# A two-layer trunk: the first strip's loads, squares and sums, and the place of a head's second mean

### Which function is being tuned?

```python
def _rmsnorm(x, g):
    y = x * lax.rsqrt(jnp.mean(x * x, axis=-1, keepdims=True) + NORM_EPS)
    return y * g

# layer 0: attention mixer; its projection is w_in_mix (21 strips of 256 columns here)
h = _rmsnorm(x, gn[0]);  z = h @ w_in_mix;  q, k = _rope(z[...], pos), _rope(z[...], pos)
x = x + _rmsnorm(attention(q, k, v, caches) @ w_out_mix, gn[1])
x = x + _rmsnorm(_mlp(_rmsnorm(x, gn[2]), w_ff1, w_ff2), gn[3])
# layer 1: retention mixer, 4 heads; o is [tokens, head, 512]
mu = jnp.mean(o, axis=-1, keepdims=True)
var = jnp.mean(jnp.square(o - mu), axis=-1, keepdims=True)
o = (o - mu) * lax.rsqrt(var + GN_EPS)
y = jax.nn.silu(gate) * o.reshape(N, L, RET_V);  y @ w_out_ret      # then norms and MLP again
```

### What was edited?

The first strip is loaded ahead of `x`, in two halves with a semaphore each; `x` follows in two halves, then strip 1 and the matrices. ScalarE rounds strip 0 first, then `x`, then strip 1, then squares four tiles at a time into `y`; VectorE splits strip 0 first and adds the squares in three operations (GpSimd has no part in it). Rounding and splitting of strip 2 move ahead of the root and its reciprocal. The mean stands behind the second tile of strip 1's product. In the retention stage a head's second mean moves from the end of one strip to the middle of the next, into bank 4; the keys' transposes wait for the centring instead of the root; the next head's first state read waits for the root; VectorE's scaling moves one step back, behind the decay.

```diff
@@ -312,7 +312,7 @@
         sq_sum, ms_done, rms_done, rs_done = map(sem, ("sq_sum", "ms_done", "rms_done", "rs_done"))
-        t_done, x_done, xsq_done, xacc = map(sem, ("t_done", "x_done", "xsq_done", "xacc"))
+        t_done, x_done = map(sem, ("t_done", "x_done"))
         rope_mul, rope_out, trigR_done, kz_done, sel_done = map(
@@ -330,6 +330,7 @@
         half_round, half_split = sem("half_round"), sem("half_split")
+        half_landed, x_landed2, x0_sum, xsq0 = map(sem, ("half_landed", "x_landed2", "x0_sum", "xsq0"))
         half_used, sq_half, xsq2, x_sum = map(sem, ("half_used", "sq_half", "xsq2", "x_sum"))
@@ -374,10 +375,14 @@
             sp.dma_start(col[:, :], cols).then_inc(cols_in, 16)
-            sp.dma_start(x[:, :, :], x_in).then_inc(x_landed, 16)
-            sp.dma_start(raw[:, 0, :], wst[MIX_ORDER[0]]).then_inc(w_landed[0], 16)
+            for c, arrived in ((slice(0, HALF_STRIP), half_landed), (slice(HALF_STRIP, KT * SC), w_landed[0])):
+                sp.dma_start(raw[:, 0, c], wst[MIX_ORDER[0]][:, c]).then_inc(arrived, 16)
+            for c, arrived in ((slice(0, KT // 2), x_landed), (slice(KT // 2, KT), x_landed2)):
+                sp.dma_start(x[:, c, :], x_in[:, c, :]).then_inc(arrived, 16)
+            sp.dma_start(raw[:, 1, :], wst[MIX_ORDER[1]]).then_inc(w_landed[1], 16)
             sp.dma_start(mat[:, :, :], mats).then_inc(mats_in, 16)
-            for s in range(1, RAWS):
+            for s in range(2, RAWS):
                 sp.dma_start(raw[:, s, :], wst[MIX_ORDER[s]]).then_inc(w_landed[s], 16)
@@ -490,18 +495,6 @@
         def _(pool):
-            def sum_squares(b):
-                for k in range(KT):
-                    pool.wait_ge(xsq_done, KT * b + k + 1)
-                    if k == 0:
-                        nc.gpsimd.tensor_copy(sumsq[:, :], sq[:, 0, :]).then_inc(xacc, 1)
-                    else:
-                        pool.wait_ge(xacc, KT * b + k)
-                        nc.gpsimd.tensor_tensor(sumsq[:, :], sumsq[:, :], sq[:, k % 2, :], ALU.add).then_inc(xacc, 1)
-            sum_squares(0)
@@ -571,22 +564,27 @@
-            def first_product(b, s, out):
-                if b == 0:
-                    pe.wait_ge(half_split, 1)
-                else:
-                    pe.wait_ge(l_split, s + 1)
+            def first_product(out):
+                pe.wait_ge(half_split, 1)
                 for k in range(KT):
-                    if b == 0 and k == KT // 2:
+                    if k == KT // 2:
                         pe.wait_ge(l_split, 1)
-                    pe.wait_ge(hx_split, KT * b + k + 1)
+                    pe.wait_ge(hx_split, k + 1)
                     for m in range(2):
-                        mm = tile_product(s, out, hH, hL, m, k)
+                        mm = tile_product(0, out, hH, hL, m, k)
                 mm.then_inc(strip_used, 1)
-                if b == 0:
-                    pe.wait_ge(mats_in, 16)
-                mean_square(mean_d, sumsq[:, :], xacc, KT * (b + 1))
+            def second_product(out):
+                pe.wait_ge(l_split, 2)
+                for m in range(2):
+                    for k in range(KT):
+                        mm = tile_product(1, out, hH, hL, m, k)
+                        if (m, k) == (0, 1):
+                            pe.wait_ge(mats_in, 16)
+                            mean_square(mean_d, sumsq[:, :], x0_sum, 3)
+                mm.then_inc(strip_used, 1)
@@ -636,7 +634,9 @@
                 if p == 0:
-                    first_product(0, p, G(j))
+                    first_product(G(j))
+                elif p == 1:
+                    second_product(G(j))
                 else:
@@ -934,7 +934,7 @@
                 if h:
-                    pe.wait_ge(gn_rms, h)
+                    pe.wait_ge(centred, h)
                 for z in range(2):
@@ -1014,7 +1014,7 @@
                     if h:
-                        pe.wait_ge(os_copied, h)
+                        pe.wait_ge(gn_rms, h)
                 for q in range(4):
@@ -1040,13 +1040,15 @@
                 pe.wait_ge(o_summed, 2 * h + e + 1)
-                nc.tensor.matmul(banks[:, 5, 0:T], mean_v, (oc_sb[:, 2, :], o_sb[:, 0, :])[e], start=True,
+                nc.tensor.matmul(banks[:, 5 - e, 0:T], mean_v, (oc_sb[:, 2, :], o_sb[:, 0, :])[e], start=True,
                                  stop=True).then_inc(gn_mean, 1)
                 i = 3 * (p - HEAD_AT[h]) + j
+                if p - 5 in HEAD_AT and j == 0:
+                    mean(HEAD_AT.index(p - 5), 1)
                 if i == 0:
@@ -1084,8 +1086,6 @@
                     mean(h, 0)
-                if i == 14:
-                    mean(h, 1)
@@ -1146,15 +1146,6 @@
-            def pre_norm_first():
-                for k in range(KT):
-                    if k == KT // 2:
-                        round_strip(1, 1)
-                    if k >= 2:
-                        act.wait_ge(xacc, k - 1)
-                    nc.scalar.activation(sq[:, k % 2, :], x[:, k, :], ACT.Square).then_inc(xsq_done, 1)
-                root(0)
@@ -1224,17 +1215,22 @@
             load_sqrt(0)
+            for arrived, done, c in ((half_landed, half_round, slice(0, HALF_STRIP)),
+                                     (w_landed[0], h_round, slice(HALF_STRIP, KT * SC))):
+                act.wait_ge(arrived, 16)
+                nc.scalar.activation(wH[:, 0, c], raw[:, 0, c], ACT.Copy).then_inc(done, 1)
             act.wait_ge(cols_in, 16)
-            act.wait_ge(x_landed, 16)
             nc.scalar.activation(rms[:, 0:1], col[:, 0:1], ACT.Copy).then_inc(relu_sq, 1)
             for k in range(KT):
+                if k % (KT // 2) == 0:
+                    act.wait_ge(x_landed2 if k else x_landed, 16)
                 round_x(k, 0, 0)
-            act.wait_ge(w_landed[0], 16)
-            for sem_, c in ((half_round, slice(0, HALF_STRIP)), (h_round, slice(HALF_STRIP, KT * SC))):
-                nc.scalar.activation(wH[:, 0, c], raw[:, 0, c], ACT.Copy).then_inc(sem_, 1)
-            pre_norm_first()
+            round_strip(1, 1)
+            for c in (slice(0, KT // 2), slice(KT // 2, KT)):
+                nc.scalar.activation(y[:, c, :], x[:, c, :], ACT.Square).then_inc(xsq0, 1)
+            round_strip(SPL, SPL)
+            root(0)
@@ -1251,7 +1247,7 @@
             for p in range(S_MIXOUT):
-                if p + SPL < S_MIXOUT:
+                if 0 < p < S_MIXOUT - SPL:
                     round_strip(p + SPL, p + SPL)
@@ -1416,7 +1412,7 @@
                 act.wait_ge(gn_mean, 2 * (h + 1))
-                nc.scalar.activation(rms[:, :], banks[:, 5, 0:T], ACT.Sqrt, bias=gn_eps).then_inc(gn_rms, 1)
+                nc.scalar.activation(rms[:, :], banks[:, 4, 0:T], ACT.Sqrt, bias=gn_eps).then_inc(gn_rms, 1)
@@ -1429,6 +1425,8 @@
                     round_y(GATE_AT.index(p))
+                if p - 5 in HEAD_AT and j == 0:
+                    head_root(HEAD_AT.index(p - 5))
                 if i == 0:
@@ -1444,8 +1442,6 @@
                     square(h)
-                if i == 14:
-                    head_root(h)
@@ -1556,7 +1552,7 @@
                 nc.vector.tensor_tensor(acc[:, :, :], src, both(trigR[:, 1, :]), ALU.mult).then_inc(g_dve, 1)
-                if s is not None:
+                if at is not None:
                     split_strip(s + SPL, at + SPL)
@@ -1592,20 +1588,27 @@
                 dve.wait_ge(first, count)
+            for ready, c, done in ((half_round, slice(0, HALF_STRIP), half_split), (h_round, slice(HALF_STRIP, KT * SC), l_split)):
+                dve.wait_ge(ready, 1)
+                nc.vector.tensor_tensor(wL[:, 0, c], raw[:, 0, c], wH[:, 0, c].bitcast(F32), ALU.subtract).then_inc(done, 1)
             dve.wait_ge(cols_in, 16)
                 split_x(0, k, 0, 0)
-            for ready, c, done in ((half_round, slice(0, HALF_STRIP), half_split), (h_round, slice(HALF_STRIP, KT * SC), l_split)):
-                dve.wait_ge(ready, 1)
-                nc.vector.tensor_tensor(wL[:, 0, c], raw[:, 0, c], wH[:, 0, c].bitcast(F32), ALU.subtract).then_inc(done, 1)
             split_strip(1, 1)
+            dve.wait_ge(xsq0, 2)
+            for n, out in ((4, y[:, 0:4, :]), (2, y[:, 0:2, :]), (1, sumsq.unsqueeze(1))):
+                if n < 4:
+                    dve.wait_ge(x0_sum, 2 - n // 2)
+                nc.vector.tensor_tensor(out, y[:, 0:n, :], y[:, n:2 * n, :], ALU.add).then_inc(x0_sum, 1)
+            split_strip(SPL, SPL)
             pre_norm(0)
             def rope(p, rj, to, t0):
-                rotate(p, USER[p], USER[p], rj, lambda z: to[:, t0 + z:t0 + z + 1, :], p)
+                rotate(p, USER[p], USER[p], rj, lambda z: to[:, t0 + z:t0 + z + 1, :], p if p else None)
@@ -1883,14 +1886,14 @@
                     pad_low(h)
-                if p - 5 in HEAD_AT and j == 0:
-                    scale(HEAD_AT.index(p - 5))
                 if p in GATE_AT and j == 0:
                     decay(h)
```

(2 more changed lines are left out.)

### What did one profiled run look like?

How to read it: one execution, slowest core, us unless ns; L and a number is a source line. 1 busy time by engine, 2 the same in 40 slices (tenths; PEclk the granted TensorE clock), 3 DMA queues, 4 the chain that set the end, 5 groups by cost and what they waited for, 6 DMA issues and landing times.

```text
span 1075.1 us, 17317 instructions
## 1 busy us (share of the span) xinstructions
PE 996.6 (93%) x7348; PEld 905.7 (84%) x7348; DVE 602.9 (56%) x765; ACT 435.2 (40%) x552; POOL 44.2 (4%) x80
## 2 busy tenths in 40 slices
PE   4999999999689999999799999998999899999994
PEld 4988998565678999999787877788789789999993
DVE  4766653246467565334584667577574765553344
ACT  5222233256455454333443262534444545543330
POOL 3310000000000000000000000010000000000000
PEclk9999999599889999999899999999999899999997
DMA  9787859435433544544634847666574344444411
GB/s 354 272 276 269 272 167 365 150 101 193 172 123 124 184 157 159 169 181 157 226 130 171 298 191 260 260 241 239 209 281 157 118 155 143 172 157 159 173 59 44
DMA packets 50156, 206.60 MB, mean 192 GB/s; under 512 B 3504, under 2 KB 3888, under 8 KB 34224
## 3 DMA queue, kind: packets, MB, share of 16 engines
q1 hardware_dynamic: 44352, 181.40, 48.4%
q0 software_dynamic: 5744, 24.33, 5.7%
HBM read 181.39 MB, written 24.33 MB: 191 GB/s over the span
## 4 chain that ended last, share of the span: by engine, by line
PE 83%; DVE 9%; ACT 5%; issue 2%; POOL 1%; DMA 1%; DVEq 0%; SPq 0%; ACTq 0%; POOLq 0%
PE banks L566 22%; PE banks L567 21%; PE banks L568 21%; PE banks L732 3%; DVE wL L1482 2%; PE banks L1020 1%; PE banks L665 1%; PE banks L776 1%; PE banks L984 1%; DVE norms L1487 1%; PE banks L831 1%; PE banks L613 1%; ACT wH L1141 1%; PE banks L792 1%; PE banks L1031 1%
## 5 line engine op out<-in xcount | busy, mean ns | idle before, releaser
L566 PE MATMUL banks<-hH,wH 128*128 128x288 f32 x1248 | 381.9, 306 | 39.5 <-DVE hL L1491 16.1
L1482 DVE TENSOR_TENSOR wL<-raw,wH 128x2048 fp32r<-128x2048 f32 x117 | 268.1, 2291 | 201.3 <-ACT wH L1141 201.1
L1141 ACT ACTIVATE wH<-raw 128x2048 fp32r<-128x2048 f32 x117 | 224.0, 1915 | 381.2 <-PE banks L568 379.2
L567 PE MATMUL banks<-hL,wH 128*128 128x288 f32 x1248 | 374.3, 300 | 0.0
L568 PE MATMUL banks<-hH,wL 128*128 128x288 f32 x1248 | 374.1, 300 | 0.0
L566 PEld LDWEIGHTS banks<-hH,wH 128*128 128x128 f32 x1248 | 241.8, 194 | 57.7 <-issue 45.0
L567 PEld LDWEIGHTS banks<-hL,wH 128*128 128x128 f32 x1248 | 240.9, 193 | 0.5
L568 PEld LDWEIGHTS banks<-hH,wL 128*128 128x128 f32 x1248 | 240.8, 193 | 0.0
L567 PE MATMUL banks<-aL,wH 128*128 128x288 f32 x512 | 151.0, 295 | 0.0
L568 PE MATMUL banks<-aH,wL 128*128 128x288 f32 x512 | 150.9, 295 | 0.0
L566 PE MATMUL banks<-aH,wH 128*128 128x288 f32 x512 | 150.2, 293 | 0.0
(11 more groups left out here) (265 smaller groups left out, 1023.1 us busy)
## 6 DMA issues: line engine op xcount, KB each, us to landing
raw<-wst SPq DMA_DIRECT2D x121, 1024.0 KB, 4.9
cache_sb<-kcache SPq DMA_DIRECT2D x14, 1024.0 KB, 6.2
sslot<-state SPq DMA_DIRECT2D x11, 1024.0 KB, 6.9
sstate_out<-sslot POOLq DMA_DIRECT2D x11, 1024.0 KB, 8.6
raw<-vcache SPq DMA_DIRECT2D x6, 1024.0 KB, 9.8
cache_sb<-vcache SPq DMA_DIRECT2D x6, 1024.0 KB, 6.9
raw<-state SPq DMA_DIRECT2D x5, 1024.0 KB, 8.1
sstate_out<-raw POOLq DMA_DIRECT2D x5, 1024.0 KB, 5.5
```

The source lines that it names most:

```text
L566: nc.tensor.matmul(out[:, m, :], wH[:, u % 2, c], hi[:, k, :], start=first, stop=False)
L567: nc.tensor.matmul(out[:, m, :], wH[:, u % 2, c], lo[:, k, :], start=False, stop=False)
L1141: nc.scalar.activation(wH[:, at % SPL, :], raw[:, raw_slot(at), :], ACT.Copy).then_inc(h_round, 1)
L1482: nc.vector.tensor_tensor(wL[:, at % SPL, :], raw[:, raw_slot(at), :], wH[:, at % SPL, :].bitcast(F32), ALU.subtract).then_inc(l_split, 1)
```

### How long did it take before?

| | us |
|---|---|
| median of 3 runs | 1074.33 |
| lowest and highest | 1071.32, 1075.55 |
| the profiled execution | 1077.07 |
| its span | 1075.1 |
| TensorE busy | 996.6 (93%) |
| VectorE busy | 602.9 (56%) |
| ScalarE busy | 435.2 (40%) |
| GpSimd busy | 44.2 (4%) |
| mean granted TensorE clock | 0.962 of full |

### Faster or slower?

Run time went down by 1.0%.

| | before | after |
|---|---|---|
| median, us | 1074.93 (4 runs) | 1062.82 (4 runs) |
| lowest and highest | 1071.32, 1075.55 | 1062.35, 1063.62 |
| span of the profiled execution | 1075.1 | 1061.7 |
| mean granted TensorE clock of it | 0.962 | 0.970 |

The ratio is 0.9895, with a 95% interval of 0.9875 to 0.9915: about 11 us less. Its profiled execution took 1077.07 us at a mean clock at the bottom of its range (0.962 to 0.971), so the two traces lie further apart (13.4 us) than the typical runs do.

The account below looks back on a forecast made before the run. TensorE was taken to bound the kernel where the change acts, once it has begun. The sum was 6.5 (start) + 1.0 (retention stage) - 0.3 (last head), about 7 us: 1067.3 us, between 1063.5 and 1071.3.

Parts of the forecast that it names:

- the failed step: Retention stage: only one of the transposes waited for the root, 1.4 us; the gain was counted as 1.0 us.
- the mean's other waits: Retention stage: apart from the transposes' 1.4 us for the root, these belong to the first mean and stay.
- 0.3 us for the last head: End of the retention stage: the last head's scaling comes later and may cost some tenths, 0.3 us in the sum.
- 6.5 us at the third product: Start: the third product starts about 6.5 us earlier than before, and TensorE's own time after it keeps the gain.
- TensorE was to begin at 8.3 us: Start: strip 0 is rounded and split under the load of x, so TensorE begins near 8.3, 4.5 us earlier.
- the first half of `x`: Start's loads: at the same queue's 413 GB/s it lands at 7.2 us, the second half at 8.6.
- The first strip was put at 8.5 us: Start: the first strip took 8.3 us in all before, and now ends near 16.8.
- The gap of 1.98 us ahead of the mean: Start: two tiles of strip 1 cover most of VectorE's sums, expected at 17.9, so it shrinks to about 0.5 us.
- 0.5 to 1 us was to go back ahead of the third product: Start: the third product needs the first rotation's reads, put at 25.2 us, so 0.5 to 1 us is lost again.

### Why was the prediction right in its direction, and wrong in its terms and its range?

**The outcome.** Forecast were 1067.3 us, 7 us less, in a range of 1063.5 to 1071.3; measured were 1062.82, or 12.1 us less by the medians. Faster by more than 0.5% was given the highest chance, 0.69, and came. The time lies 0.7 us below the range, which the runs do not separate from its edge: the interval of the ratio, 0.9875 to 0.9915, is 1061.5 to 1065.8 us.

**The main cause of the measured outcome.** Two gains of about the same size that add up. With only the start changed (loads, order, squares, sums) the kernel took 1067.97 us beside 1073.16 (5.2 us less, ratio 0.9952), with only the retention stage changed (place and bank of the second mean) 1066.86 beside 1073.16 (6.5 us less, ratio 0.9939); the product of the ratios, 0.9891, is within noise the 0.9895 of both. In the traces the start saves 3.9 us and the retention stage 4.5, together 8.4, by TensorE's waits and its earlier beginning; what is measured beyond them goes with the granted clock. In the retention stage the two edits need each other; in the start the new sums gain alone, and the new order of the loads only beside them.

**The retention stage was mis-sized: the failed step.** The prediction gave it 1.0 us. It said that only the transposes' wait for the root, 1.4 us, would go, and that "the mean's other waits belong to the first mean and stay". The trace before has it the other way round. Two means of head 0 (L1043), and ahead of them the VectorE sum that each one waits for (L1855):

```profile
613.09 0.46 DVE L1855 TENSOR_TENSOR y<-y 128x288 f32<-128x288 f32 x1
...
619.04 0.46 DVE L1855 TENSOR_TENSOR y<-y 128x288 f32<-128x288 f32 x1
```

```profile
613.61 0.75 PE L1043 MATMUL banks<-y,mat 128*128 128x288 f32 x2
619.55 0.75 PE L1043 MATMUL banks<-y,mat 128*128 128x288 f32 x2 [1.25 <-DVE y L1855]
```

The bracket stands at the second mean. The prediction rested on a wait of 1.2 us that was read for a stretch with both means in it and given to the first, which began as its sum ended. Of the 6.7 us in 5 waits, the four second means had 5.0 and one first mean 1.7. With only the retention stage changed the mean's waits were 1.7 us, those 5.0 less. The new place has six tile products of the next strip in front of it (18 matmuls, 2.4 us at 0.13 each) to cover VectorE's sums, and in the changed kernel the same mean starts without any wait:

```profile
612.80 0.65 PE L1043 MATMUL banks<-y,mat 128*128 128x288 f32 x2
613.29 1.04 PE L931 MATMUL banks<-mat,vTr 128*128 128x128 f32 x8
614.16 0.60 PE L941 MATMUL banks<-mat,kr 128*128 128x128 f32 x4
```

The transposes of the next head's keys (L941) follow without a wait, since they write bank 5 and the root reads bank 4. With the later place but the old bank they waited 4.1 us in all, and the kernel took 1072.33 us beside 1073.16; with the new bank at the old place it took 1071.60.

**What the retention stage gave back.** The prediction allowed 0.3 us for the last head. It was 1.3 us: VectorE's chain of split, reciprocal, scaling, gate and split (785.2 to 797.5 us after) is as long as before (12.3 us), and TensorE, no longer stopped by the mean, reaches the strip behind it sooner. Another 1.4 us went at head 1, where the padded keys' transposes meet ScalarE's table load (1.28 us) and root ahead of the token copies.

Between the reciprocals on either side of the stage, with only the start changed and then with the whole change:

```profile
545.14 1.94 DVE L1483 RECIPROCAL norms<-norms 128x288 f32<-128x288 f32 x1
...
835.83 1.95 DVE L1483 RECIPROCAL norms<-norms 128x288 f32<-128x288 f32 x1 [2.11 <-ACT norms L1171]
```

```profile
545.24 1.95 DVE L1483 RECIPROCAL norms<-norms 128x288 f32<-128x288 f32 x1
...
831.41 1.95 DVE L1483 RECIPROCAL norms<-norms 128x288 f32<-128x288 f32 x1 [2.11 <-ACT norms L1171]
```

290.69 us against 286.17: 4.5 us, at a granted clock of 1.00 in both. The waits of this stretch fall by 3.8 (10.7 to 6.9). Each stand (a wait of TensorE) costs some 0.16 us more than its length, an estimate: a matmul takes 0.29 us, and without a wait the next starts 0.13 after it. With the new place but the old bank the same stretch took 290.15 us, with the new bank but the old place 289.00: 0.5 and 1.7 us less, against 4.5 for both. (With the place alone a stretch of lower clock, 0.62 from 622 to 626 us, came behind its longest stand and is in the 290.15.)

**The start was over-sized.** Forecast were 6.5 us at the third product, measured 3.9 at the first read of its result.
- TensorE was to begin at 8.3 us and began at 9.96: the first half of `x` landed at 8.6 us, not 7.2, the second at 10.2, not 8.6. The forecast let each load finish before the next took any bandwidth. The Trainium skill, "DMA: Bandwidth & Descriptors", section "Queues, rings and completion order", says of loads issued by one engine that completion isn't FIFO, as a load is spread over several rings. The trace shows only a mild form of that: the two halves of the strip and of `x` landed in the order of issue, but some 2.2 MB had moved by 8.6 us (the rates of its 0.75 us slices summed), and only 1.7 MB were queued up to the end of the first half of `x`, so the loads behind it had taken a share.
- The first strip was put at 8.5 us (8.3 to 16.8) and took 9.4 (9.96 to 19.35), with matmuls spaced by 0.24 us for its first 5.9 us; before it took 8.5, with 4.2 us of them. That the earlier beginning is the cause is not shown, as one of four executions with the old start had 5.9 us at that spacing too.
- The gap of 1.98 us ahead of the mean was to shrink to 0.5 and vanished; the low clock behind it went too.
- 0.5 to 1 us was to go back ahead of the third product. It was 1.67. The wait was named rightly, for the first rotation's reads, but its sum (root, reciprocal, scaled angles, two multiplications) left out strip 2's rounding and split, which the change puts ahead of the root and the reciprocal: ScalarE comes to the root only at 21.17 us, VectorE to the reciprocal only at 23.50.
- With the new squares and sums alone the kernel took 1071.31 us beside 1072.53, and the third product's result was read 2.5 us earlier; with the loads and their order alone it took 1074.98, and the result was read 0.25 us later, as TensorE then stood 3.6 us for GpSimd's sums.

**The clock was left out of the sum.** The start and the retention stage account for 3.9 + 4.5 = 8.4 us of the 13.4 between the two spans; the execution profiled before was, at 1077.07 us, slower than all its other runs (1076.92 the slowest). The rest has no change of work behind it: between 181 and 220 us alone 2.2 us went at a granted clock of 0.72 before and 0.79 after, with equal waits; 1.3 us between 552 and 616 us, whose first 20 us stood at 0.91 before and 1.00 after, and 1.2 behind the retention stage. It is not a fixed gift of the change: the kernel before had mean clocks from 0.962 to 0.971 in 44 runs, with only the start changed 0.965 to 0.970, with only the loads and their order changed 0.960 to 0.971. The stretch of the attention stage that starts at 181 us took 38.28 us before, but 37.0 to 37.2 in three other executions with the old start, and 36.0 to 36.1 in the four with any edit of the start, one of which reached it no earlier than before; why is open. A common slope over all 102 runs is 0.76 us for each 0.001 of mean clock; brought to a clock of 0.967 by it, which is worked out and not measured, the change is worth 7.9 us, and the start or the retention stage alone 3.7. Whether the changed kernel's clock of 0.970 in all four runs follows from its fewer stands or from too few runs stays open. The nearness of the forecast of 7 to these 7.9 is a cancelling of two errors, 2.6 us too much at the start (6.5 against 3.9) and 3.8 too little in the retention stage (0.7 against 4.5).

### What carries over to other kernels?

Before giving a wait to one of several instructions of a line, look at the bracket of each one in the timeline: a total over a window doesn't say which stood. An instruction in TensorE's in-order stream that waits for another engine is best moved behind work that doesn't, and the buffer that it writes must be one that its new neighbours don't need; here, between the same two instructions, place alone gave 0.5 us, buffer alone 1.7, both 4.5. And where a kernel spends a long stretch at the lower clock (here the 20 us from 191 to 211 of the attention stage, at 0.50), the same program can differ by several microseconds from run to run, so a sum of waits needs a margin of that size.

### What did the runs show of the hardware?

In the first strip the matmuls follow each other by 0.24 us and then by 0.13, yet the profile's windows give a granted clock of 1.00 throughout (12.8 to 17.2 us before, 12 to 16 us after). Timeline of the changed kernel:

```profile
15.38 0.44 PE L560 MATMUL banks<-hL,wH 128*128 128x288 f32 x1
15.62 0.44 PE L561 MATMUL banks<-hH,wL 128*128 128x288 f32 x1
...
16.30 0.30 PE L559 MATMUL banks<-hH,wH 128*128 128x288 f32 x1
16.43 0.30 PE L560 MATMUL banks<-hL,wH 128*128 128x288 f32 x1
```

So at the beginning of a program the granted clock of the profile can't be relied on, and the spacing has to be read: 0.24 us for 288 columns is the lower of the two levels (1.2 and 2.4 GHz), 0.13 us the higher. The spacing turned at 17.1 us before, 15.9 after and 14.7 with only the loads and their order changed, that is 4.2, 5.9 and 4.7 us behind TensorE's first matmul; three more executions with the old start had 4.5, 4.5 and 5.9 us, and one with only the squares and sums changed 3.0. So of the 2.9 us that TensorE began earlier, up to 1.7 went by at the lower level, about half of it lost, but how much of that is chance these runs do not say. The Trainium skill, "TensorE: Matmul & The Clock Gate", section "What's actually happening", says that the rate depends on how busy the engine has been, names an idle and a busy state with one level each, and says that the moment of the change differs from run to run. The delays of 4.2 to 5.9 us in four executions with the same start agree with the last of these. Why the attention stage stays at 0.50 for longer in some executions than in others no run here shows.
